# Convolution stacks loaded from ScalarE's DMA queue, start-up inputs in long rows, and softmax copies placed before later exponentials

**Profile.** One profiled execution on the slowest core, in us unless ns is written; L12 is line 12 of the kernel. 1 busy time (PEld: TensorE's weight loads), 2 busy tenths in 40 slices (PEclk: granted clock), 3 DMA queues, 4 the chain that ended last, 5 costly groups with the idle time before them and its releaser, 6 DMA issues.

```text
span 3655.9 us, 52557 instructions; the slowest of 8 cores (3637.2 to 3655.9 us)
## 1 busy us (share of the span) xinstructions
PE 3377.2 (92%) x18704; PEld 1594.8 (44%) x18704; DVE 1396.9 (38%) x2223; ACT 1241.0 (34%) x2018; POOL 52.6 (1%) x134
## 2 busy tenths in 40 slices
PE   3974799999999999999999999999999999999998
PEld 2432344444444444444444444444444444444443
DVE  1313334235432454326442354324543263424443
ACT  1111442125422444125422354224441254223541
POOL 0000000000000000000000000000000000000000
PEclk9997899999999999999999999999999999999999
DMA  8999999756344643446435653456434464446432
GB/s 162 224 216 212 217 242 214 232 187 194 127 153 158 210 163 123 160 167 201 153 128 178 193 180 139 144 160 207 162 124 167 163 208 150 136 171 205 160 124 79
DMA packets 133609, 630.01 MB, mean 172 GB/s; under 512 B 15728, under 2 KB 58608, under 8 KB 77296
## 3 DMA queue, kind: packets, MB, share of 16 engines
q1 hardware_dynamic: 114640, 553.77, 45.1%
q0 software_dynamic: 9504, 63.97, 11.6%
q10 hardware_dynamic: 9216, 8.92, 0.8%
HBM read 605.10 MB, written 85.46 MB: 189 GB/s over the span
## 4 chain that ended last, share of the span: by engine, by line
PE 79%; DMA 8%; DVE 5%; another core or an unknown queue 3%; ACT 2%; issue 2%; SPq 1%; DVEq 0%; ACTq 0%; POOLq 0%
PE ps L561 48%; PE ps L602 15%; PE ps L734 4%; PE ps L660 3%; DMA sb_hid<-ascratch 3%; PE ps L637 3%; DMA wscratch<-sb_wslots 2%; PE ps L574 2%; PE ps L577 2%; PE ps L531 1%; DMA sb_wslots<-ffn_w_down 1%; DVE sb_tmpd L1212 1%; DVE sb_hid L1218 1%; ACT sb_gv L985 1%
## 5 line engine op out<-in xcount | busy, mean ns | idle before, releaser
L561 PE MATMUL ps<-sb_xg,sb_wslots 128*128 128x512 bf16 x3584 | 785.5, 379 | 0.0
L602 PE MATMUL ps<-sb_hid,sb_wslots 128*128 128x512 bf16 x2816 | 627.9, 380 | 11.2 <-DMA sb_wslots<-ffn_w_down 11.2
L561 PE MATMUL ps<-sb_gv,sb_wslots 128*128 128x512 bf16 x2688 | 584.8, 380 | 4.7 <-DMA sb_wslots<-ffn_w_gu 3.9
L561 PEld LDWEIGHTS ps<-sb_xg,sb_wslots 128*128 128x128 bf16 x3584 | 350.5, 98 | 422.4
L1115 DVE TENSOR_TENSOR sb_hid<-ps,sb_tmpf 128x512 bf16<-128x512 f32 x352 | 243.4, 692 | 656.2 <-PE ps L561 545.8
L602 PEld LDWEIGHTS ps<-sb_hid,sb_wslots 128*128 128x128 bf16 x2816 | 275.4, 98 | 344.8 <-issue 15.7
L561 PEld LDWEIGHTS ps<-sb_gv,sb_wslots 128*128 128x128 bf16 x2688 | 262.6, 98 | 321.0 <-issue 7.1
L561 PE MATMUL ps<-sb_xn,sb_wslots 128*128 128x512 bf16 (+1 forms) x1664 | 381.7, 373 | 2.0 <-DVE sb_xn L1103 1.8
L845 ACT ACTIVATE sb_sq<-sb_hr 128x512 bf16<-128x512 f32 (+1 forms) x328 | 199.5, 612 | 296.2 <-DVE sb_hr L1295 296.2
L561 PE MATMUL ps<-sb_hid,sb_wslots 128*128 128x512 bf16 x1280 | 293.8, 379 | 0.0
L850 ACT ACTIVATE sb_xg<-sb_hr,sb_vecs 128x512 bf16<-128x512 f32 x192 | 137.6, 717 | 356.5 <-DVE sb_hr L1135 275.3
(11 more groups left out here) (133 smaller groups left out, 2721.5 us busy)
## 6 DMA issues: line engine op xcount, KB each, us to landing
sb_wslots<-wscratch SPq DMA_DIRECT2D x326, 1024.0 KB, 5.5
sb_wslots<-wscratch SPq DMA_DIRECT2D x112, 704.0 KB, 4.3
wscratch<-sb_wslots SPq DMA_DIRECT2D x42, 1024.0 KB, 17.2
sb_hid<-ascratch SPq DMA_DIRECT2D x256, 135.0 KB, 5.5
sb_wslots<-ffn_w_gu POOLq DMA_DIRECT2D x22, 1024.0 KB, 21.8
sb_hr<-x SPq DMA_DIRECT2D x8, 2048.0 KB, 10.7
y<-sb_hr SPq DMA_DIRECT2D x8, 2048.0 KB, 9.9
sb_wslots<-w_in POOLq DMA_DIRECT2D x12, 1024.0 KB, 25.0
```

What stands on the lines that cost most here:

```text
L561: ins = e.matmul(po[:, 0:n], wv[:, c, cc * P:(cc + 1) * P], src[:, c, 0:n], start=c == 0, stop=c == DC - 1)
L602: ins = e.matmul(po[:, :], wv[:, j, :], hid[:, j, :], start=j == 0, stop=j == FC - 1)
```

**Old kernel.**

| what | before |
|---|---|
| median of 3 runs | 3684.3 us (3662.9 to 3854.71) |
| profiled execution, its own time | 3657.5 us |
| span of the profile (slowest core; all cores 3637.2 to 3655.9 us) | 3655.9 us |
| TensorE (PE) busy | 3377.2 us, 92% |
| VectorE (DVE) busy | 1396.9 us, 38% |
| ScalarE (ACT) busy | 1241.0 us, 34% |
| chain that ended last | PE 79%, DMA 8%, DVE 5% |
| memory input (`mem`), from issue to landing | 53.8 us (1024 KB) |
| first tile input (`x`), from issue to landing | 11.6 us (2048 KB) |
| stack reads, from issue to landing, median | 5.5 us (135 KB) |

**Task.**

```python
h = x
h = h + 0.5 * swiglu(rms_norm(h, ffn1_norm), ffn1_w_gu, ffn1_w_down)      # 1024 -> 2816 -> 1024
p = rms_norm(h, mix_norm) @ w_in + b_in                                   # 1024 -> 6144
a_val, a_gate, b_u, b_v, g_a, g_b = jnp.split(p, split_at, axis=-1)
a = a_val * sigmoid(a_gate)
a = causal_depthwise_conv(a, conv_w, conv_b)                              # width 31, per channel
y_a = silu(layer_norm(a, conv_ln_g, conv_ln_b)) @ w_a_out
v = layer_norm(gelu(b_v), sgu_ln_g, sgu_ln_b)                             # chunks of 128, 4 groups
y_b = (gelu(b_u) * (tril(sgu_w) @ v + sgu_b)) @ w_b_out
h = h + (sigmoid(g_a) * y_a + sigmoid(g_b) * y_b) @ w_out
memn = rms_norm(mem, mem_norm)
h = h + cross_attention(rms_norm(h, xattn_norm), memn, w_q, w_kv, w_o)    # 4 heads, 256 memory tokens
h = h + 0.5 * swiglu(rms_norm(h, ffn2_norm), ffn2_w_gu, ffn2_w_down)
y = rms_norm(h, final_norm)
```

**Modification.** Three things are done. The stack reads move from SyncE's queue to ScalarE's queue in all tiles: the first three of a tile are issued among the gates of the GLU, the other five each behind the gelu of the chunk three before. At the start, `mem` and the 32 tokens ahead of the core's part (`xh`) are loaded with one contiguous row per partition into other buffers, and the small constants for the spatial gate and the identity come as one array of 1280 columns; the halo mask becomes a column of `vecs`. In attention the copies of turned tiles 0 and 1 stand before the exponentials of groups 2 and 3, and VectorE takes the first maxima before it waits for the norm.

```diff
-    xh_d = dram_in("xh", [P, DC, HALO])
-    mem_d = dram_in("mem", [P, DC, NMEM])
+    xh_d = dram_in("xh", [P, DC * HALO])
+    mem_d = dram_in("mem", [P, DC * NMEM])
-    bc_d = dram_in("bc", [P, 512])
-    hmask_d = dram_in("hmask", [P, 1])
-    ident_d = dram_in("ident", [P, P])
-    tril_d = dram_in("tril", [P, P])
-    sguw_d = dram_in("sgu_w", [4, P, P])
+    gate_d = dram_in("gate", [P, 1280])
...
-    xhr = hr[:, 1, :, NMEM:NMEM + HALO]
-    sguw_s = gv[:, 0, 0:512].rearrange("p (g s) -> p g s", s=P)
-    tril_s = gv[:, 0, 512:512 + P]
-    bct = gv[:, 1, 0:512]
+    xhr = lnst[:, 0, 0:DC * HALO].rearrange("p (c n) -> p c n", n=HALO)
+    gate_s = gv[:, 0:2, :].rearrange("p a b -> p (a b)")[:, 0:1280]
+    sguw_s = gate_s[:, 0:512].rearrange("p (g s) -> p g s", s=P)
+    tril_s = gate_s[:, 512:640]
+    ident = gate_s[:, 640:768]
+    bct = gate_s[:, 768:1280]
+    mem_s = gv[:, 2:4, :].rearrange("p a (b n) -> p (a b) n", n=NMEM)
...
-        def stacks(it, lo, hi):
-            for c in range(lo, hi):
-                n = it * DC + c
-                s = n % NST
-                if n >= NST:
-                    e.wait_ge(S["pe_grp"], tables.conv[n - NST])
-                e.wait_ge(a_sem[c], 16 * (it + 1))
-                for j in range(4):
...
-        e.dma_start(out=hr[:, 1, :, 0:NMEM], in_=mem_d[:, :, :]).then_inc(c_sem["mem"], 16)
-        e.dma_start(out=ident[:, :], in_=ident_d[:, :]).then_inc(c_sem["ident"], 16)
-        e.dma_start(out=sguw_s, in_=sguw_d.rearrange("g t s -> t g s")).then_inc(c_sem["sguw"], 16)
...
-        e.dma_start(out=hr[:, 1, :, NMEM:NMEM + HALO], in_=xh_d[:, :, :]).then_inc(c_sem["xh"], 16)
+        e.dma_start(out=gv[:, 2:4, :].rearrange("p a b -> p (a b)"), in_=mem_d[:, :]).then_inc(c_sem["mem"], 16)
+        e.dma_start(out=gate_s, in_=gate_d[:, :]).then_inc(c_sem["gate"], 16)
+        e.dma_start(out=lnst[:, 0, 0:DC * HALO], in_=xh_d[:, :]).then_inc(c_sem["xh"], 16)
...
-        stores(m0 + 7)
-        stacks(0, 0, 3)
-        stores(m0 + 11)
-        stacks(0, 3, 7)
-        stores(m0 + 13)
-        stacks(0, 7, 8)
         stores(m0 + 20)
...
-            a0 = at + 19 + NSLOT
-            weights(a0 + 2)
-            stacks(it, 0, 3)
-            weights(a0 + 6)
-            stacks(it, 3, 7)
-            weights(a0 + 8)
-            stacks(it, 7, 8)
-            weights(a0 + 14)
+            weights(at + 33 + NSLOT)
...
+        def stack_load(it, c):
+            n = it * DC + c
+            s = n % NST
+            if n >= NST:
+                e.wait_ge(S["pe_grp"], tables.conv[n - NST])
+            e.wait_ge(a_sem[c], 16 * (it + 1))
+            for j in range(4):
+                src = bass.AP(tensor=adram, offset=c * P * (HALO + TT) + 1 + j,
+                              ap=[[HALO + TT, 32], [32 * (HALO + TT), 4], [1, STW]])
+                e.dma_start(out=stack[32 * j:32 * j + 32, s, :, :], in_=src).then_inc(st_sem[s], 16)
...
         def glu_first():
...
+            stack_load(0, 0)
             e.wait_ge(S["halo_rdy"], 2)
             for c in range(4, DC):
                 a_store(0, c)
+            stack_load(0, 1)
+            stack_load(0, 2)
...
                     if c:
                         a_store(it, c - 1)
+                    if c >= 4 and c - 4 < NST:
+                        stack_load(it, c - 4)
                 a_store(it, DC - 1)
...
                 e.activation(hid[:, c, :], ps[:, :], AF.Gelu_apprx_tanh, bias=vcol(V_BIN + 16 + c)).then_inc(S["u_rdy"], 1)
                 g_n += 2
+                if c + NST < DC:
+                    stack_load(it, c + NST)
                 if c == 3:
...
             exps(1, g_n + 2)
+            turned(0, g_n + 6)
             exps(2, g_n + 4)
-            turned(0, g_n + 6)
+            turned(1, g_n + 9)
             exps(3, g_n + 7)
-            turned(1, g_n + 9)
             turned(2, g_n + 18)
...
             own(ins)
+            if tc == 0:
+                norm()
             e.tensor_scalar(snb[:, tc, :], smx[:, tc, :], rtok[:, 4 + tc:5 + tc], -1.0, ALU.mult, ALU.mult).then_inc(S["nb_rdy"], 1)
...
         def attention(h):
             nonlocal g_n
-            norm()
```

More of the change, by code:

```diff
@@ L31 @@
 V_SLNB = V_SLNG + 8
-NV = V_SLNB + 8
+V_HMASK = V_SLNB + 8
+NV = V_HMASK + 1
 NBANK = 6
@@ L275, in build_program @@
     vecs = sb("vecs", [P, NV], F32)
-    ident = sb("ident", [P, P], F32)
     identb = sb("identb", [P, P], BF16)
     ones_bf = sb("ones_bf", [P, P], BF16)
-    hmask = sb("hmask", [P, 1], F32)
     cst = sb("cst", [P, 4], F32)
@@ L332, in build_program @@
     vws = [vtok[:, :, :].rearrange("p a (b n) -> p (a b) n", n=TT), xg[:, :, :]]
-    c_sem = {k: sem("c_" + k) for k in ("vecs", "ident", "hmask", "bc", "bvb", "sguw", "tril", "mem", "xh")}
+    c_sem = {k: sem("c_" + k) for k in ("vecs", "gate", "bvb", "mem", "xh")}
     scr_sem = [sem("scr%d" % i) for i in range(len(sids))]
@@ L412, in stores @@
                 w_n += 1
-        def stacks(it, lo, hi):
-            for c in range(lo, hi):
-                n = it * DC + c
-                s = n % NST
-                if n >= NST:
-                    e.wait_ge(S["pe_grp"], tables.conv[n - NST])
-                e.wait_ge(a_sem[c], 16 * (it + 1))
-                for j in range(4):
-                    src = bass.AP(tensor=adram, offset=c * P * (HALO + TT) + 1 + j,
-                                  ap=[[HALO + TT, 32], [32 * (HALO + TT), 4], [1, STW]])
-                    e.dma_start(out=stack[32 * j:32 * j + 32, s, :, :], in_=src).then_inc(st_sem[s], 16)
-        e.dma_start(out=hr[:, 1, :, 0:NMEM], in_=mem_d[:, :, :]).then_inc(c_sem["mem"], 16)
-        e.dma_start(out=ident[:, :], in_=ident_d[:, :]).then_inc(c_sem["ident"], 16)
-        e.dma_start(out=sguw_s, in_=sguw_d.rearrange("g t s -> t g s")).then_inc(c_sem["sguw"], 16)
-        e.dma_start(out=tril_s, in_=tril_d[:, :]).then_inc(c_sem["tril"], 16)
-        e.dma_start(out=bct, in_=bc_d[:, :]).then_inc(c_sem["bc"], 16)
-        e.dma_start(out=hr[:, 1, :, NMEM:NMEM + HALO], in_=xh_d[:, :, :]).then_inc(c_sem["xh"], 16)
-        e.dma_start(out=hmask[:, :], in_=hmask_d[:, :]).then_inc(c_sem["hmask"], 16)
+        e.dma_start(out=gv[:, 2:4, :].rearrange("p a b -> p (a b)"), in_=mem_d[:, :]).then_inc(c_sem["mem"], 16)
+        e.dma_start(out=gate_s, in_=gate_d[:, :]).then_inc(c_sem["gate"], 16)
+        e.dma_start(out=lnst[:, 0, 0:DC * HALO], in_=xh_d[:, :]).then_inc(c_sem["xh"], 16)
         e.dma_start(out=hr[:, 0, :, :], in_=x_d[0]).then_inc(x_sem[0], 16)
@@ L762, in pe_program @@
                 proj(wv, cc, xn, NMEM, "xn_rdy" if p == 0 and cc == 0 else None)
-        e.wait_ge(c_sem["ident"], 16)
         e.wait_ge(S["sguw_rdy"], 1)
@@ L767, in pe_program @@
         for g in range(4):
-            ins = e.transpose(ps[:, g * P:(g + 1) * P], sguw_s[:, g, :], ident[:, :])
+            ins = e.transpose(ps[:, g * P:(g + 1) * P], sguw_s[:, g, :], ident)
         closed(ins)
@@ L1023, in act_program @@
         for c in range(DC):
-            square(hr[:, 1, c, 0:NMEM], NMEM)
+            square(mem_s[:, c, :], NMEM)
         rms(NMEM)
@@ L1170, in mixer @@
                     ps = full(g_n)
-                    if c == 3:
-                        e.wait_ge(c_sem["hmask"], 16)
                     e.wait_ge(S["hg_rdy"], k.up("hg_rdy", 4))
@@ L1179, in mixer @@
                     own(ins)
-                    e.tensor_scalar(aT[:, c - 3:c + 1, 0:HALO], aT[:, c - 3:c + 1, 0:HALO], hmask[:, 0:1], None,
+                    e.tensor_scalar(aT[:, c - 3:c + 1, 0:HALO], aT[:, c - 3:c + 1, 0:HALO], vcol(V_HMASK), None,
                                     ALU.mult).then_inc(S["halo_rdy"], 1)
@@ L1306, in dve_program @@
         for c in range(DC):
-            normalised(hr[:, 1, :, 0:NMEM], V_G_MEM, i, c, xn, "xn_rdy", NMEM)
-        e.wait_ge(c_sem["sguw"], 16)
-        e.wait_ge(c_sem["tril"], 16)
+            normalised(mem_s, V_G_MEM, i, c, xn, "xn_rdy", NMEM)
+        e.wait_ge(c_sem["gate"], 16)
         for g in range(4):
@@ L1315, in dve_program @@
         e.tensor_copy(WsT[:, :, :].rearrange("p g t -> p (g t)"), ps[:, :]).then_inc(S["wst_rdy"], 1)
-        e.wait_ge(c_sem["ident"], 16)
-        e.tensor_copy(identb[:, :], ident[:, :]).then_inc(S["identb_rdy"], 1)
-        e.wait_ge(c_sem["bc"], 16)
+        e.tensor_copy(identb[:, :], ident).then_inc(S["identb_rdy"], 1)
         ps = full(g_n + 1)
@@ L1419, in _pack_inputs @@
     bc = np.broadcast_to(f(inputs["sgu_b"][0]).reshape(1, -1), (P, 512))
+    sguw = f(inputs["sgu_w"][0]).transpose(1, 0, 2).reshape(P, 512)
+    gate = np.concatenate([sguw, np.tril(np.ones((P, P))), np.eye(P), bc], axis=1)
     shared = {
[L1421 to L1424, removed]
+        "bvb": np.ascontiguousarray(bvb), "gate": f(gate),
         "ffn1_w_gu": gate_up(inputs["ffn1_w_gu"][0]), "ffn1_w_down": down(inputs["ffn1_w_down"][0]),
@@ L1443, in _pack_inputs @@
```

(12 more changed lines are left out.)

**Forecast.** DMA engines bind the first tile, TensorE the rest. Terms of 23 + 15 = 38 us, with the maxima 40 us, lead from 3662.9 to 3684.3 us to about 3630 us, 8 in 10 between 3585 and 3672.

**Outcome.** The kernel needs nearly the same time, 0.48% less.

The ratio of the changed kernel to the one before is 0.9952 (95% interval 0.993 to 0.9974): 0.48% faster, about 17.6 us on 3664 us. The medians of 20 runs, 3725.55 us after and 3678.16 us before, can't be set against each other, because in many of these runs, of either kernel, the cores of a die ran at a lower clock; the ratio is of the others. The profiled execution took 3657.5 us, as the one before did, with the same span of 3655.9 us.

What follows compares the result with a forecast made beforehand.

Steps and rivals of the forecast that it cites:

- the softmax copies: Attention: the second copy fits ScalarE's gap before the last exponentials; values start 3.3 us earlier a tile, 23 us in seven.
- the first tile: Set-up and first tile: most of 113 us of waits turn into waits for weights; 15 us gained.
- the stacks in later tiles: Later tiles: at most some 8 us gained, against a lag of 2.6 us over five stacks a tile; net zero.
- the earlier maxima: VectorE in attention: first maxima taken before the wait for the norm; a little, raising 38 us to 40 us.
- The way to slower that the prediction named: Convolutions: ScalarE blocks on stores, stacks behind the gelu come late; 2 us at each of 40, 80 us, near 3715 us.

Runs made afterwards that it cites:

- the long rows alone: Kernel before the change with only the contiguous one-row-per-partition loads at the start, stack reads and softmax order unchanged: ratio 0.9993 (0.998 to 1.0006).

**Why the direction was right and the size wrong.**

The forecast was 40 us faster; measured were 17.6 us (ratio 0.9952). The sum was 23 us for the softmax copies, 15 us for the first tile, nothing for the stacks in later tiles, and 2 us for the earlier maxima. Measured are 48 us, nothing that can be told from the spread, and a loss of 30 us: 48 - 30 = 18. That the time came out near the forecast at all is luck in part: 23 us too little for softmax offset half of the 45 us too much in the other two terms.

**The softmax copies were right in mechanism and half in size.** Forecast: the second copy fits into ScalarE's gap before the last exponentials, so the values start 3.3 us earlier in each tile. TensorE's wait before the values did fall by 3.4 us, from 4.80 to 1.37 us. The second wait of a tile for copies stayed, as forecast. Two more gains were priced too low or not at all. VectorE takes its first maxima before it waits for the norm, for which the forecast had 2 us in all; TensorE's wait for the first scaled group, six times 1.4 us in tiles 2 to 7 of the kernel before, is gone:

```profile
PE ps L726 <- DVE sb_gv L1254: 8.4, 6, 1.4
```

This wait ends ahead of the first moved copy in a tile, so it is put down to the edit of VectorE; the two edits were not run apart. The third gain is the clock. Before, the 64 matmuls of the values took 9.57 us behind a wait of 4.80 us, at a granted clock of 0.74; now they take 7.15 us behind one of 1.37 us, at 1.00 (windows of the third tile before and after: busy us by engine, granted clock, DMA share, GB/s):

```profile
1381.10:1390.70 9.60, 9.56 (x67) 7.58 (x68) 3.52 (x8) 0.00 (x0) 0.00 (x0) 0.74 0.17 70
...
1387.20:1394.40 7.20, 7.20 (x69) 6.46 (x70) 4.97 (x10) 2.25 (x8) 0.00 (x0) 1.00 0.67 276
```

Over all later tiles the values' stage, from the first to the last of their matmuls, went from 19.4 to 17.4 us. Together 40.8 - 33.9 = 6.9 us a tile and 48 us over seven, from the first score to the last value. With this part alone the kernel had a ratio of 0.9885.

**The stacks in later tiles were the step that failed, and they are why the result is small.** The prediction argued over the time that ScalarE spends on issues: a lag that grows to 2.6 us over five stacks, which would be absorbed, so net zero. No lag built up: the reads of chunks 3 to 6 all go out about 2.1 us behind the convolution that frees their buffer. What the prediction did not ask is which transfers are under way at that moment. What grew is the landing of the read of chunk 6, one in eight, from 5.6 to 11.7 us. With the stack reads alone on ScalarE's queue the kernel was slower, at 1.0111, and the convolution stage, from the first to the last convolution matmul of a tile, went from 30.5 to 35.4 us; in the whole change it is 34.7, so 4.2 us a tile and 30 us over seven.

The cause is a meeting of transfers. Before, SyncE issued stack reads and weight transfers in one order: the stack of chunk 6 went out when its buffer came free, 0.15 us after the convolution of chunk 3, ahead of the two 1 MB weight transfers that refill the slots of the first convolution's and the first projection's weights. These two start 2.0 us after that convolution in both kernels (medians 2.02 and 1.97 us), when the projection behind it is done. ScalarE issues the stack behind the gelu of chunk 3, 2.06 us after the convolution, and so together with them: in the third tile the transfers start at 1274.87 us and the read at 1274.96. Two stack reads of the changed kernel, chunk 5 and then chunk 6 (one source line, windows of the third tile):

```profile
L879 ACTq DMA_DIRECT2D sb_hid<-ascratch x4: 309/452/453, 1270.9 to 1272.2; - x4
...
DMA to landing us min/median/max: 4.0/4.4/4.6
...
L879 ACTq DMA_DIRECT2D sb_hid<-ascratch x4: 310/452/1237, 1275.0 to 1276.3; - x4
...
DMA to landing us min/median/max: 7.2/9.1/10.4
```

The queues in the window from 1274.6 to 1288 us (packets, MB, share of 16 engines; q10 is ScalarE's, q1 SyncE's):

```profile
q10 hardware_dynamic: 1429, 1.36, 46.4%
q1 hardware_dynamic: 288, 2.10, 45.5%
```

Same bytes, same queue, twice the time, while the two queues take nearly equal parts of the engines, 46.4% and 45.5%. The Trainium skill states how they meet ("DMA: Bandwidth & Descriptors", section "Issuing engines are not separate DMA queues": DMAs started by different engines run on the same 16 DMA engines and interleave); by that rule another queue brings a read no transfer time of its own, and these two shares agree. In the kernel before, the same pair met the stack of chunk 7 in place of chunk 6, since SyncE put them in front of it (one source line, the reads of chunks 6 and 7):

```profile
L424 SPq DMA_DIRECT2D sb_hid<-ascratch x4: 302/371/1777, 1264.4 to 1267.3; - x4
...
DMA to landing us min/median/max: 3.1/4.5/5.4
...
L424 SPq DMA_DIRECT2D sb_hid<-ascratch x4: 324/528/617, 1268.8 to 1270.3; - x4
...
DMA to landing us min/median/max: 9.9/10.3/11.0
```

There, however, issue at once left 10.3 us until the stack was needed, against a landing of 10.5 us, so the wait was 0.5 us in the mean, and the convolution behind it took its usual 1.91 us. In the changed kernel 8.4 us are left for 11.7. The proof is the run in which SyncE held these two weight transfers until the last stack had landed, with all else as in the changed kernel: the stack of chunk 6, issued as late as in the changed kernel, landed in 4.8 us, the stage fell to 29.8 us, below that of the kernel before, and the ratio to 0.9865. Issued 1.8 us earlier, ahead of the two transfers, the stack landed in 9.1 us, the stage was 31.5 us and the ratio 0.9893. With nearly the same lead (1.9 us) it had landed in 5.6 us before, when the transfers stood behind it in its own queue; so a part of the loss seems to come from the separate queue, which no run shows alone.

Of the 4.2 us, 2.9 are the wait itself, which rose from 0.5 to 3.4 us a tile (means of all cores), and 1.1 the convolution of chunk 6 behind it, which took 2.99 us in the mean in place of 1.91. The slowest core had the longest waits before; its sums over tiles 2 to 7, before and after:

```profile
PE ps L637 <- DMA sb_hid<-ascratch: 7.5, 6, 2.6
...
PE ps L604 <- DMA sb_hid<-ascratch: 20.4, 6, 4.6
```

The slow convolution fits the clock. Two windows of its third tile, behind a wait of 3.47 us (TensorE busy, then the other engines, granted clock, DMA share, GB/s):

```profile
1287.40:1291.50 4.10, 4.10 (x39) 1.59 (x31) 0.00 (x0) 1.21 (x3) 0.00 (x0) 0.71 0.03 8
1291.50:1296.00 4.50, 4.50 (x46) 1.81 (x45) 0.00 (x0) 2.90 (x6) 0.00 (x0) 1.00 0.00 0
```

Here the convolution takes 3.33 us in place of 1.91. The grant of 0.71 lies between TensorE's two levels, 1.2 GHz (0.50) and 2.4 GHz (1.00), so the lower one was in force for a part of these 4.1 us; behind them it is 1.00 again.

**The first tile was judged rightly, but even 15 us were too many.** The prediction held that transfers bind it, so that most of the 113 us of waits at the start and for the first stack would turn into waits for weights. The wait at the start largely did, and the wait for the stack stayed. With the long rows alone TensorE began at 13 us in place of 57, was 10 us ahead at the first down-projection and 2.5 us at the end of the tile, and the ratio was 0.9993 (0.998 to 1.0006). In the whole change waits for weights rose from 30.0 to 66.4 us. The wait for the first stack did not shrink on the other queue either, 62.6 us against 56.1. Its four reads went out 13.5 us earlier than before, from 301.8 us on, each issued in less than 0.8 us, but the last landed at 372.0 us (369.5 before):

```profile
L879 ACTq DMA_DIRECT2D sb_hid<-ascratch x4: 329/494/785, 301.8 to 303.5; - x4
...
DMA to landing us min/median/max: 40.4/55.2/68.5
```

So what was late was the landing, not the issue, at a time when the DMA engines were full: their share was 1.02 from 300 to 323 us and 1.01 from 323 to 382. The next two stacks did stand still at their issue. Timeline of ScalarE in the first tile of the changed kernel, and the window:

```profile
323.27 58.62 ACTq L879 DMA_DIRECT2D sb_hid<-ascratch  x8
381.97 1.28 ACT L922 ACT_TABLE_LOAD   x1 [85.39 <-issue]
...
323.00:382.00 59.00, 5.14 (x40) 1.94 (x40) 0.00 (x0) 0.03 (x1) 1.06 (x2) 0.56 1.01 240
```

These eight issues took 58.62 us, 7.3 us each in the mean, and ScalarE executed nothing for 85.39 us. With the stacks alone moved, the first tile ended 7 us later than before (660.9 to 669.0 us on the six cores, against 654.5 to 660.7), which is hardly more than the cores differ by; whether these issues are the reason was not tried.

**The way to slower that the prediction named** (ScalarE blocked, and a stack late at every convolution, 80 us) was half true: a stack issued behind the gelu is late, but one in eight, and because it meets the weight transfers there, not because ScalarE is blocked.

**What to carry to other kernels.**

Moving a transfer to another engine's queue changes the moment of its issue and gives up the order that one queue kept: look up which large transfers start in the same microsecond, and keep them off the urgent small read. Here a wait that held them back did so fully (stage 29.8 us), while an earlier issue on the other queue removed three quarters of the loss. Price a move by the landing time of each read against the time that its consumer leaves it, one by one, because a median over all reads (4.5 us after, 5.5 us before) looked better while one in eight cost 4 us a tile. And where transfers bind a stage, an earlier start of the compute engine is worth little: 44 us at the start were 2.5 us at the end of the tile here.

**What the runs showed of the hardware beyond that.**

The length of the last wait alone doesn't tell whether TensorE's clock falls. A convolution behind a wait of 2.64 us (the kernel before) took 1.91 us, and so did one behind 2.35 us (with the issue of chunk 7's stack moved ahead of ScalarE's copies). But one behind 1.94 us took 2.99 us when the stack of chunk 6 was issued earlier; there two shorter waits stood just ahead of it, and the granted clock was 0.62 from 1266 to 1269 us (core 5, third tile):

```profile
1263.12 0.38 PE L612 MATMUL ps<-sb_sq,sb_ones_bf 128*128 128x512 bf16 x1 [0.86 <-ACT sb_sq L932]
1263.70 0.38 PE L612 MATMUL ps<-sb_sq,sb_ones_bf 128*128 128x512 bf16 x1 [0.20 <-ACT sb_sq L934]
...
1266.03 2.99 PE L604 MATMUL ps<-sb_hid,sb_wslots 128*32 128x512 bf16 x32 [1.94 <-DMA sb_hid<-ascratch]
```

A DMA issue of 128 rows took ScalarE's queue 0.31 to 0.45 us as a rule in later tiles (the reads of chunk 5 above) and 7.3 us in the mean for the eight of the first tile. Full engines alone don't explain it: with the DMA share at 1.02, the four issues of the first stack, with fewer transfers outstanding on that queue, took 0.33 to 0.79 us. SyncE's queue stood still too in the kernel before, up to 20.6 us for one such issue, but SyncE has no compute in this kernel to hold up.
